# Four U fetches of the next tile put between the last four V fetches of a tile, in a two-layer trunk with product-key experts

## The chip, the cores and the metric

One core of a Trainium2 chip runs the whole program in one launch. The metric is the time of the device in microseconds. The engines are named as in the profile: PE (TensorE, matmuls), PEld (its weight loads), DVE (VectorE), ACT (ScalarE), POOL (GpSimd) and SP (SyncE). DMA transfers are issued by SP, ACT and POOL and carried by the core's 16 DMA engines.

## The reference

The input is 256 tokens of 1024 float32 numbers, and there are two layers. Each layer has four kinds of mixers between an input and an output projection, and behind them the expert part that this case is about:

```python
def _peer(h, w_q, sub_keys, exp_u, exp_v):
    ...
        q = (xc @ w_q).reshape(PEER_CHUNK, PEER_HEADS, 2, half)
        s = jnp.einsum('thce,cne->thcn', q, sub_keys).astype(jnp.float32)
        sv, si = lax.top_k(s, PEER_TOPK)
        ...
        top, pos = lax.top_k(cand, PEER_TOPK)
        eidx = jnp.take_along_axis(cidx, pos, axis=-1)
        g = jax.nn.softmax(top, axis=-1)
        a = jax.nn.gelu(jnp.einsum('td,thkd->thk', xc, exp_u[eidx]).astype(jnp.float32))
        return jnp.einsum('thk,thkd->td', (g * a).astype(exp_v.dtype), exp_v[eidx])

def reference(x, ...):
    for l in range(DEPTH):
        ...
        x = x + jnp.concatenate([oa, ob, oc, od], axis=-1) @ w_out[l]
        x = x + _peer(_rmsnorm(x, norm_ffn[l]), peer_w_q[l], peer_sub_keys[l], peer_u[l], peer_v[l])
    return _rmsnorm(x, final_norm)
```

So every token picks 16 experts of 16,384 for each of 8 heads, 128 picks in all, and each pick needs a row of U (1024 numbers, for a dot with the token) and a row of V (1024 numbers, to be weighed and summed).

## The kernel before

The 256 tokens are two tiles of 128, one token to a partition. With two layers there are four tiles to work through, in the order (layer, tile) = (0, 0), (0, 1), (1, 0), (1, 1). The picks of a tile are numbered 0 to 127. Pick p of a tile is, for all 128 tokens at once, one indirect DMA that gathers 128 rows of U (line 1599, `fetch_u`) and one that gathers 128 rows of V (line 1608, `fetch_v`). POOL issues all of them, one behind the other.

What happens to a pick: DVE multiplies the U rows with the token's normed vector and sums to a dot (line 1175), ACT makes gelu of it, multiplies by the gate and spreads the weight into a diagonal matrix (lines 565, 570 and 576), and PE multiplies that diagonal with the V rows into two banks of sums, `pe_sum` (line 867; the profile has four matmul records for one pick). Once the last pick is summed, DVE adds the banks to `x` (lines 1204 and 1205, `add_pe_sums`).

Buffers: there are 8 slots for U rows and 8 for V rows (`SLOTS`), pick p uses slot p % 8 of each. `fetch_u` of pick n waits until the dot of pick n - 8 is made (`dot_done`), `fetch_v` until PE has summed pick n - 8 (`pe_summed`). V fetches trail U fetches by four picks (`V_LAG`): behind the U fetch of pick p comes the V fetch of pick p - 4. Behind the U fetch of pick 127 the four V fetches that are left, 124 to 127, come in a row.

The program runs in steps. In a step the picks of one tile (`that`) are worked off while the next tile (`this`) goes through its mixers and its search for experts. The order on each engine is written out by hand: at named points of the next tile's work the list `PACE_BY_POINT` says up to which pick DVE, ACT and PE have to be by then (ACT two picks and PE four behind DVE). At the end of the step DVE searches the first part (two heads, 32 picks) of the next tile's experts and writes their numbers (line 1293, `experts_ready`), then makes the dots up to pick 127, then waits for PE and adds the sums. Then the engines meet: each one waits for the others' `step_done`, and the next step begins. POOL's part of a step is `fetch_until(that, PICKS)`, the rest of the tile's fetches, and then the first 8 U fetches of the next tile, with 4 V fetches between the last of them (`POOL_LEAD` is 8). The next tile's first dot comes on DVE only in the next step.

In the first step there are no picks from before, and in the last step there is no next tile. So there are three steps in which one tile's fetches are followed by those of the next.

The steps' large weights are loaded by SP in pieces of 1 to 1.2 MB, and ACT loads some small ones at a layer's start.

Of the kernel before, what the change touches and what calls it, by code (L numbers as in the profile page):

```python
# [8 lines left out]
def bass_hybrid_trunk_peer(  # L9
# [47 lines left out]
    PICKS = PH * TOPK  # L57
# [11 lines left out]
    V_LAG = 4  # L69
# [99 lines left out]
    with ctx:  # L169
# [145 lines left out]
        def pe_picks_before(n):  # L315

            return n - dve_picks_before(n)
# [36 lines left out]
        def steps_with(which_set):  # L354
# [44 lines left out]
            def step(name, eng, pre, gat, nxt):  # L399
# [8 lines left out]
                if pre:  # L408
# [6 lines left out]
                    this = layer * T + t  # L415
                that = g_layer * T + gt if gat else None
# [1156 lines left out]
                def gpsimd_program(pool):  # L1573
                    G = nc.gpsimd
                    fetched_picks = {that: POOL_LEAD + FIRST if z_kept else POOL_LEAD}

                    placed = []

                    def wait_place(row):


                        if gat or row in placed:
                            return
                        placed.append(row)
                        touched = range(row * D // (KC * WC), ((row + 1) * D - 1) // (KC * WC) + 1)
                        if NW + 1 - RING in touched:
                            pool.wait_ge(s_filled, S_AT["peerq", 1] + 1)
                        elif 2 in touched or 3 in touched:
                            pool.wait_ge(s_filled, S_AT["next z", 7] + 1)
                        elif 0 in touched or 1 in touched:  # L1590
                            pool.wait_ge(s_filled, S_AT["next z", 5] + 1)

                    def fetch_u(tile, p):

                        n, b = tile * PICKS + p, p % SLOTS
                        wait_place(U_AT[b])
                        if n >= SLOTS:
                            pool.wait_ge(dot_done, n - SLOTS + 1)
                        G.indirect_dma_start(rows_uv[:, U_AT[b], :], None, experts_u,  # L1599
                                             bass.IndirectOffsetOnAxis(ap=expert[:, tile % T, p:p + 1], axis=0)).then_inc(u_loaded[b], 16)  # L1600

                    def fetch_v(tile, p):

                        n, b = tile * PICKS + p, p % SLOTS
                        wait_place(V_AT_ROW[b])
                        if n >= SLOTS:
                            pool.wait_ge(pe_summed, pe_picks_before(n - SLOTS) + 1)
                        G.indirect_dma_start(rows_uv[:, V_AT_ROW[b], :], None, experts_v,  # L1608
                                             bass.IndirectOffsetOnAxis(ap=expert[:, tile % T, p:p + 1], axis=0)).then_inc(v_loaded[b], 16)

                    def fetch_until(tile, last):


                        for p in range(fetched_picks.get(tile, 0), last):
                            if p % PART == 0:
                                pool.wait_ge(experts_ready, p // PART if tile == that else parts_before + 1)
                            elif gat is None and p == TOPK:
                                pool.wait_ge(experts_ready, 2)
                            fetch_u(tile, p)
                            if p >= V_LAG:  # L1620
                                fetch_v(tile, p - V_LAG)
                            if p == PICKS - 1:
                                for q in range(PICKS - V_LAG, PICKS):
                                    fetch_v(tile, q)
                        fetched_picks[tile] = max(last, fetched_picks.get(tile, 0))

                    if not pre:
                        fetch_until(that, PICKS)
                        last = slice(T - 1, T)
                        pool.wait_ge(final_ms, 1)  # L1630
                        G.tensor_tensor(rstd[:, last], ms[:, last], half_neg[:, 0:1], ALU.pow).then_inc(final_rstd, 1)
                        return

                    if gat:
                        fetch_until(that, PICKS)
                    fetch_until(this, POOL_LEAD if gat else POOL_LEAD + FIRST)

                {"sync": sync_program, "scalar": scalar_program, "tensor": tensor_program,
# [147 lines left out]
```

## Time and profile before

| | |
|---|---|
| time, median of 3 runs | 1596.01 us (1594.19 to 1599.3) |
| time of the profiled execution | 1593.28 us |
| its span | 1591.4 us |
| DVE busy | 1007.1 us, 63% of the span |
| PE busy | 1316.8 us, 83% |
| ACT busy | 655.4 us, 41% |
| POOL busy | 966.3 us, 61% |
| moved by DMA | 609.45 MB, mean 383 GB/s |
| of these by the gathers of POOL's queue | 536.94 MB |

The time is that of the device for the whole program. The span is from the first to the last instruction in the trace of one execution. An engine's busy time says only how long it had an instruction under way. A row of the timeline gives start, duration, engine, line and operation, the number of instructions merged into it, and in brackets how long the engine had been idle before and what ended that. "Issue to landing" of a DMA is the time from POOL's issue to the arrival of the last byte as its semaphore shows it.

### The profile page before, as it was taken

How to read it: one execution, taken by the hardware profiler on the slowest of the kernel's cores; microseconds unless marked ns; L12 is line 12 of the kernel's file. 1: busy time of each engine (PE TensorE's matmuls, PEld its weight loads, DVE VectorE, ACT ScalarE, POOL GpSimd, SP SyncE). 2: the span in 40 equal slices, each digit the busy share in tenths (PEclk: the TensorE clock that was granted, in tenths of full speed). 3: DMA queues.
4: the chain of work that ended last, by engine and by line, in shares of the span. 5: the costliest groups of instructions: out<-in, count | busy, mean ns of one | idle time of the engine just before them, and what ended most of it. 6: DMA issues, size and time to landing. Idle time of an engine off the chain costs nothing. (4 is left out here: it accounts for less than half of the span.)

```text
span 1591.4 us, 15592 instructions
## 1 busy us (share of the span) xinstructions
PE 1316.8 (83%) x3892; PEld 639.9 (40%) x3892; DVE 1007.1 (63%) x2787; ACT 655.4 (41%) x2062; POOL 966.3 (61%) x1032
## 2 busy tenths in 40 slices
PE   7886898799896987899797897889889777777776
PEld 5554443354442443443253353445345322222222
DVE  1565477768664876668564766756758688446544
ACT  3522444654343435464334433446434343334332
POOL 0006577666664665677565576557757677777772
PEclk9898999899997999999999999999999999999999
DMA  9139999999999999999999999999999999999996
GB/s 368 41 108 400 352 410 409 409 374 407 411 406 406 376 407 411 409 411 408 409 407 408 379 403 410 409 388 409 407 410 409 409 409 409 410 409 409 409 410 275
DMA packets 177288, 609.45 MB, mean 383 GB/s; under 512 B 18352, under 2 KB 19632, under 8 KB 177200
## 3 DMA queue, kind: packets, MB, share of 16 engines
q0 software_dynamic: 147456, 536.94, 85.1%
q1 hardware_dynamic: 27616, 68.88, 11.4%
q10 hardware_dynamic: 2128, 2.65, 0.5%
q8 instruction: 33, 0.54, 0.1%
q14 instruction: 55, 0.45, 0.1%
HBM read 607.34 MB, written 1.05 MB: 382 GB/s over the span
## 5 line engine op out<-in xcount | busy, mean ns | idle before, releaser
L867 PE MATMUL pe_sum<-rows_uv,diag 128*128 128x512 f32 x2040 | 980.4, 620 | 210.2 <-DMA rows_uv<-in_experts_v,expert 144.4
L1175 DVE SCALAR_TENSOR_TENSOR rows_uv<-rows_uv,h_bank 128x1024 f32<-128x1024 f32 x512 | 607.9, 1219 | 287.9 <-DMA rows_uv<-in_experts_u,expert 261.5
L1599 POOL DMA_INDIRECT rows_uv<-in_experts_u,expert x512 | 484.1, 946 | 381.1 <-DVE rows_uv L1175 134.6
L867 PEld LDWEIGHTS pe_sum<-rows_uv,diag 128*128 128x128 f32 x2040 | 375.6, 195 | 758.0 <-issue 609.5
L1608 POOL DMA_INDIRECT rows_uv<-in_experts_v,expert x512 | 481.0, 939 | 222.9 <-issue 126.5
L565 ACT ACTIVATE gelus<-dots 128x1 f32<-128x1 f32 x512 | 101.0, 197 | 392.6 <-DVE rows_uv L1175 390.3
L576 ACT ACTIVATE diag<-id_sb,weights 128x128 f32<-128x128 f32 x510 | 204.8, 402 | 16.7
L570 ACT ACTIVATE weights<-gelus,gate 128x1 f32<-128x1 f32 x512 | 150.7, 294 | 16.7 <-ACT gelus L565 0.2
L988 PE MATMUL s_bank<-ring,hT 128*128 128x308 f32 x320 | 87.8, 429 | 4.9 <-DMA ring<-in_w_in 4.3
L988 PEld LDWEIGHTS s_bank<-ring,hT 128*128 128x128 f32 x320 | 61.7, 194 | 33.5 <-issue 14.2
L1132 PE MATMUL s_bank<-hT,ring 128*128 128x128 f32 x448 | 54.1, 281 | 13.9 <-DMA ring<-in_w_q 13.9
L695 ACT ACTIVATE z<-s_bank,rstd 128x308 f32<-128x308 f32 x26 | 13.4, 516 | 122.2 <-PE s_bank L988 122.2
L1132 PEld LDWEIGHTS s_bank<-hT,ring 128*128 128x128 f32 x448 | 54.1, 198 | 21.3 <-issue 21.3
L824 ACT ACTIVATE scores<-s_bank 128x256 f32<-128x256 f32 x16 | 6.1, 384 | 107.8 <-PE s_bank L1132 107.8
L1400 DVE SCALAR_TENSOR_TENSOR scores<-v_bank,mask_sb 128x512 f32<-128x512 f32 (+1 forms) x30 | 17.5, 585 | 48.1 <-PE v_bank L953 47.7
L1112 PE MATMUL v_bank<-ring,hT 128*128 128x512 f32 x96 | 43.2, 592 | 0.0
L1238 DVE MAX8 topk<-z 128x8 f32<-128x128 f32 x128 | 28.0, 279 | 23.4 <-ACT z L830 23.1
L1175 DVE DVE_READ_ACCUMULATOR rows_uv<-rows_uv,h_bank 128x1 f32 x512 | 42.1, 82 | 0.0
L1342 DVE TENSOR_SCALAR ms<-sumsq 128x1 f32<-128x1 f32 (+2 forms) x29 | 4.6, 159 | 50.8 <-ACT scores L637 45.3
L1240 DVE FIND_INDEX8 top_i<-topk,z 128x8 uint32<-128x128 f32 x128 | 34.2, 285 | 0.0
L565 ACT ACT_TABLE_LOAD x22 | 28.2, 1283 | 0.4
L1361 DVE TENSOR_TENSOR rot<-z,rope_sb 128x64 f32<-128x64 f32 (+1 forms) x12 | 2.5, 207 | 40.2 <-ACT z L695 26.0
(192 smaller groups left out, 884.0 us busy)
## 6 DMA issues: line engine op xcount, KB each, us to landing
ring<-in_w_in SPq DMA_DIRECT2D x20, 1232.0 KB, 13.2
ring<-in_w_q SPq DMA_DIRECT2D x14, 1024.0 KB, 11.7
ring<-in_w_out SPq DMA_DIRECT2D x12, 1024.0 KB, 10.4
rows_uv<-in_experts_u,expert POOLq DMA_INDIRECT x512, 13.2
rows_uv<-in_experts_v,expert POOLq DMA_INDIRECT x512, 13.5
rows_uv<-in_w_in SPq DMA_DIRECT2D x4, 1232.0 KB, 14.2
rows_uv<-in_w_out SPq DMA_DIRECT2D x3, 1024.0 KB, 15.0
z<-in_ffn_gains SPq DMA_DIRECT2D x4, 512.0 KB, 6.9
```

The source lines that it names most:

```text
L565: A.activation(gelus[:, p:p + 1], dots[:, p:p + 1], ACT.Gelu_apprx_tanh).then_inc(dot_gelud, 1)
L570: A.activation(weights[:, p:p + 1], gelus[:, p:p + 1], ACT.Copy, scale=gate[:, tile % T, h, k:k + 1]).then_inc(weight_made, 1)
L576: A.activation(diag[:, i % DIAGS, :], id_sb[:, :], ACT.Copy, scale=weights[:, p:p + 1]).then_inc(diag_made, 1)
L867: last = nc.tensor.matmul(pe_sum[c][:, :], diag[:, i % DIAGS, :], rows_uv[:, V_AT_ROW[p % SLOTS], c * CH:(c + 1) * CH], start=(p == 0), st ...
L988: last = nc.tensor.matmul(bank[:, 0:WC], left[:, k, :], chunks[k // KH][:, k % KH, c % 2 * WC:c % 2 * WC + WC], start=(k == 0), stop=(k == ...
L1112: last = nc.tensor.matmul(banks[c][:, :], hT[:, 2 * i + k, :], chunk[:, k, c * CH:(c + 1) * CH], start=(i == k == 0), stop=(i == 3 and k = ...
L1132: last = nc.tensor.matmul(bank[:, i * P:(i + 1) * P], chunks[k // KH][:, k % KH, n * P:(n + 1) * P], hT[:, k, :], start=(k == 0), stop=(k ...
L1175: V.scalar_tensor_tensor(rows_uv[:, U_AT[b], :], rows_uv[:, U_AT[b], :], 1.0, h2_bank[:, :], ALU.mult, ALU.mult, accum_out=dots[:, p:p + 1 ...
L1238: ins = V.max(vals[:, part], src)
L1240: ins = V.max_index(numbers[:, part], vals[:, part], src)
L1599: G.indirect_dma_start(rows_uv[:, U_AT[b], :], None, experts_u, bass.IndirectOffsetOnAxis(ap=expert[:, tile % T, p:p + 1], axis=0)).then_i ...
L1608: G.indirect_dma_start(rows_uv[:, V_AT_ROW[b], :], None, experts_v, bass.IndirectOffsetOnAxis(ap=expert[:, tile % T, p:p + 1], axis=0)).th ...
```

## The change

The four V fetches that are left behind the U fetch of pick 127 are no longer issued in a row, except in the last step, which has no next tile. In their place the next tile's first four U fetches and the four V fetches alternate, U first. Each keeps its own waits, and POOL still issues them in one order: `fetch_u` of the next tile's pick 0 waits for the expert numbers (`experts_ready`) and for the dot of pick 120, and the V fetch of pick 124 is behind it. After these eight the order is that of before.

```diff
@@ -1619,7 +1619,7 @@
                             fetch_u(tile, p)
                             if p >= V_LAG:
                                 fetch_v(tile, p - V_LAG)
-                            if p == PICKS - 1:
+                            if p == PICKS - 1 and not pre:
                                 for q in range(PICKS - V_LAG, PICKS):
                                     fetch_v(tile, q)
                         fetched_picks[tile] = max(last, fetched_picks.get(tile, 0))
@@ -1632,7 +1632,11 @@
                         return
 
                     if gat:
+
                         fetch_until(that, PICKS)
+                        for p in range(V_LAG):
+                            fetch_until(this, p + 1)
+                            fetch_v(that, PICKS - V_LAG + p)
                     fetch_until(this, POOL_LEAD if gat else POOL_LEAD + FIRST)
```

## Rows read from the trace of the kernel before

**Rows 1.** The page: span, and throughput in 40 equal slices of it

```profile
span 1591.4 us, 15592 instructions
...
GB/s 368 41 108 400 352 410 409 409 374 407 411 406 406 376 407 411 409 411 408 409 407 408 379 403 410 409 388 409 407 410 409 409 409 409 410 409 409 409 410 275
```

**Rows 2.** The waits: engine, line, what it waited for, total us, times, longest

```profile
DVE rows_uv L1175 <- DMA rows_uv<-in_experts_u,expert: 261.5, 180, 3.8
```

**Rows 3.** The timeline of POOL at the first end

```profile
474.13 0.94 POOL L1608 DMA_INDIRECT rows_uv<-in_experts_v,expert  x1 [0.30 <-issue]
...
483.85 0.93 POOL L1608 DMA_INDIRECT rows_uv<-in_experts_v,expert  x1 [3.82 <-PE pe_sum L867]
485.09 0.94 POOL L1599 DMA_INDIRECT rows_uv<-in_experts_u,expert  x1 [0.30 <-issue]
...
498.75 0.94 POOL L1608 DMA_INDIRECT rows_uv<-in_experts_v,expert  x1 [0.31 <-PE pe_sum L867]
506.01 0.94 POOL L1599 DMA_INDIRECT rows_uv<-in_experts_u,expert  x1 [6.32 <-DVE rows_uv L1175]
```

**Rows 4.** Four windows: length, busy us of each engine, clock, DMA share, GB/s

```profile
498.00:502.00 4.00, 4.00 (x10) 1.52 (x8) 0.00 (x0) 0.00 (x0) 1.38 (x2) 1.00 1.03 411
518.00:538.00 20.00, 17.93 (x51) 9.25 (x50) 19.28 (x58) 10.39 (x28) 12.62 (x14) 1.00 0.95 345
898.00:918.00 20.00, 17.49 (x51) 9.30 (x50) 18.87 (x54) 10.39 (x28) 13.54 (x14) 1.00 0.96 342
1257.00:1297.00 40.00, 30.89 (x60) 11.65 (x60) 37.39 (x120) 19.45 (x59) 28.06 (x30) 0.91 1.02 407
```

**Rows 5.** The timeline of DVE at the first end

```profile
465.98 0.24 DVE L1293 TENSOR_SCALAR expert<-topk,lay 128x32 uint32<-128x32 f32 x1
...
472.54 1.22 DVE L1175 SCALAR_TENSOR_TENSOR rows_uv<-rows_uv,h_bank 128x1024 f32<-128x1024 f32 x1
...
478.83 1.22 DVE L1175 SCALAR_TENSOR_TENSOR rows_uv<-rows_uv,h_bank 128x1024 f32<-128x1024 f32 x1 [2.79 <-DMA rows_uv<-in_experts_u,expert]
...
502.13 0.69 DVE L1204 TENSOR_TENSOR x<-x,pe_sum 128x512 f32<-128x512 f32 x1 [9.03 <-PE pe_sum L867]
...
503.98 1.22 DVE L1175 SCALAR_TENSOR_TENSOR rows_uv<-rows_uv,h_bank 128x1024 f32<-128x1024 f32 x1 [0.44 <-DVE x L1205]
```

**Rows 6.** The timeline of PE at the first end, and at the second

```profile
493.27 8.82 PE L867 MATMUL pe_sum<-rows_uv,diag 128*128 128x512 f32 x20 [0.52 <-DMA rows_uv<-in_experts_v,expert]
...
860.97 3.40 PE L867 MATMUL pe_sum<-rows_uv,diag 128*128 128x512 f32 x4 [2.26 <-DMA rows_uv<-in_experts_v,expert]
...
873.79 1.95 PE L867 MATMUL pe_sum<-rows_uv,diag 128*128 128x512 f32 x4 [0.61 <-DMA rows_uv<-in_experts_v,expert]
876.35 8.82 PE L867 MATMUL pe_sum<-rows_uv,diag 128*128 128x512 f32 x20 [0.61 <-DMA rows_uv<-in_experts_v,expert]
```

**Rows 7.** The timeline of POOL at the second end

```profile
864.64 0.93 POOL L1608 DMA_INDIRECT rows_uv<-in_experts_v,expert  x1 [4.73 <-PE pe_sum L867]
867.54 0.94 POOL L1608 DMA_INDIRECT rows_uv<-in_experts_v,expert  x1 [1.96 <-PE pe_sum L867]
```

**Rows 8.** Four single fetches, from issue to landing

```profile
L1608 POOL DMA_INDIRECT rows_uv<-in_experts_v,expert x1: 932/932/932, 483.9 to 483.9; - x1
...
DMA to landing us min/median/max: 14.4/14.4/14.4
...
L1599 POOL DMA_INDIRECT rows_uv<-in_experts_u,expert x1: 936/936/936, 520.5 to 520.5; - x1
...
DMA to landing us min/median/max: 5.1/5.1/5.1
...
L1599 POOL DMA_INDIRECT rows_uv<-in_experts_u,expert x1: 934/934/934, 899.4 to 899.4; - x1
...
DMA to landing us min/median/max: 6.1/6.1/6.1
...
L1599 POOL DMA_INDIRECT rows_uv<-in_experts_u,expert x1: 936/936/936, 1264.0 to 1264.0; - x1
...
DMA to landing us min/median/max: 8.6/8.6/8.6
```

## The prediction

> Names used below: u127 is the fetch of the U rows of a tile's last pick, v127 that of its V rows, u0' and v0' those of the next tile's first pick. End 1, end 2 and end 3 are the three places where one tile's picks give way to the next one's (about 503, 886 and 1254 us). The change acts at these three and nowhere else.
>
> **What bounds the kernel now.** I read the page first. Its throughput line stands at 400 GB/s and over in most slices from the sixth to the last but one, and about 409 is the most that it shows [rows 1]. The chain of waits says the same from the other side: DVE, which makes the dots, waited 261.5 us for U rows that had not landed [rows 2]. So the DMA engines set the pace, and the kernel gets longer by any time in which they lack work, and by nothing else that I can see. One fetch is 128 rows of 4096 B, 524,288 B, which is 1.28 us at 410 GB/s. POOL needs 1.24 us per issue (483.85 to 485.09) [rows 3], only 0.04 us less. Once the queue has run dry, POOL refills it very slowly.
>
> Second, windows around the ends, to see where the engines lack work. Right up to the tile's end they don't: 411 GB/s at 498 to 502 us. The rate falls behind the first two ends, to 345 GB/s at 518 to 538 us and to 342 at 898 to 918 [rows 4]. Against 409 that is 20 x (1 - 345/409) = 3.1 us missing behind end 1 and 3.3 us behind end 2. Behind end 3 it is 407 over the 40 us from 1257.
>
> Third, the stretch around end 1 on POOL, DVE and PE. POOL issues v123 at 474.13, waits 3.82 us for PE to free a slot, issues v127 at 483.85, u0' at 485.09, and has u7' and v3' out at 498.75. Then every slot of U is full and it stands until 506.01, when the first dot of the next tile frees one [rows 3]. DVE begins that dot at 503.98, because before it come the add of PE's sums at 502.13 (after 9.03 us of waiting for PE) and the end of the step [rows 5]. PE's last group starts with v123 at 493.27 and takes 8.82 us for 20 matmul records, 4 for each of five picks [rows 6]. So the order is: last V rows land, PE sums them, DVE adds, all engines meet, DVE frees a slot, POOL issues again. This chain decides when the queue gets new work.
>
> **The change, part by part.** It adds no instruction and no byte. It moves four U fetches (u0' to u3') ahead of v124 to v127, one each.
>
> *The waits of the moved fetches.* u0' now has to wait, with v124 to v127 behind it in POOL's order, for the next tile's first expert numbers and for the dot of pick 120. The numbers are written at 465.98, before v123 is even issued; the dot of pick 120 begins at 472.54 and that of pick 123 at 478.83 [rows 5]. With 1.24 us per issue u0' would go out at 475.4, v124 at 476.6, u1' at 477.9, v125 at 479.1, u2' at 480.3, v126 at 481.6, u3' at 482.8 and v127 at 484.1, against 483.85 before. All dots are made in time. I cost these waits at 0; what hides them is that v127 had to wait 3.82 us for PE anyway. At end 2 it is the same: v126 and v127 went out at 864.64 and 867.54 after waits of 4.73 and 1.96 us [rows 7]. At end 3 POOL has no such hole, so v127 goes out 4 x 1.24 = 5.0 us later.
>
> *Where the V rows land.* v127 landed 14.4 us after its issue, at 498.3 [rows 8]. Ten fetches or so stand ahead of a new one. Four more ahead of it cost 4 x 1.28 = 5.1 us, however early POOL was. Of v124, v125 and v126 it is one, two and three rows. So the five last V rows land 2.56 us apart where they landed 1.28 us apart.
>
> *PE.* Before, PE was the slower one there: five picks back to back, 8.82 us. Where V rows come 2.56 us apart, each pick takes 1.95 to 1.96 us and PE waits 0.61 us for the next: the groups at 873.79 and 876.35 start 2.56 us apart [rows 6]. Now v123 starts when it did (nothing ahead of it has moved), v127 starts 4 x 2.56 = 10.24 us later and takes 1.96: 12.20 us in place of 8.82. The tile's sums are ready **3.4 us later**, and with them the add, the meeting of the engines, the first dot of the next tile and POOL's next issue. The group of 8.82 us is the same at all three ends, so it is 3.4 us at each. What was saved by having u0' to u3' early is nothing: at the meeting 8 U and 4 V fetches of the next tile are out in either order, and no dot of them can be made before it.
>
> *What 3.4 us cost.* That depends on how long the queue still is when POOL comes back. I read it from the time to landing of the U fetch that POOL issues after its waits for a dot. The one at 520.5 took 5.1 us, the one at 899.4 took 6.1, the one at 1264.0 took 8.6 [rows 8]. I take 5.1 as a fetch that finds an empty queue and 6.1 as one that finds hardly more. End 1 has no slack, so all 3.4 us are idle time of the DMA engines. End 2 has 0 to 1.0 us, so it costs 2.4 to 3.4, and I take 2.9. End 3 has 2.5 to 3.5 us, so it costs 0 to 0.9, and I take 0.4. From that point on DVE is all but full with the next tile's own work and its dots (19.28 and 18.87 of the 20 us in the two dips [rows 4]), so it doesn't make the delay good.
>
> Sum: 3.4 + 2.9 + 0.4 = **6.7 us**, between 5.8 and 7.7. Against the profiled execution (1593.28 us, span 1591.4) that is 1600.0. The median of the runs shown is 2.7 us above that execution, so I forecast 1596.0 + 6.7 = **1602.7 us**, slower by 0.42%.
>
> The same step by the Trainium skill: "DMA: Bandwidth & Descriptors", section "Anatomy of one DMA", puts a DMA that POOL issues at about 2.0 us plus its bytes over 436 GB/s. By that figure, as an estimate, a fetch would take 1.20 us of the engines in place of the 1.28 read here, PE would end 8 x 1.20 + 1.96 - 8.82 = 2.7 us later, and an empty queue would be left behind in 3.2 us, not 5.1. End 3 would then be free and the sum about 5 us. The row at 520.5 has the longer time, so my sum stays with it.
>
> *PE's clock.* With waits between the last picks PE may be granted less clock. Just ahead, at 860.97, a pick took 3.40 us in place of 1.95 [rows 6]. If v127's did so, each end would be 1.45 us later still, 4.3 us over three. The picks at 873.79 and 876.35 have the same 0.6 us of waiting as the new ones and ran in 1.95, so I take 0 and keep 4.3 for the range.
>
> **The rivals.**
>
> *A. POOL's hole is what counts, and the kernel gets faster.* At ends 1 and 2 POOL stood 3.82 and 4.73 us waiting for PE [rows 3, 7], and the change puts useful issues there. If the queue were nearly empty at these points, those 8.6 us would be new transfers in idle time, and the V rows would be delayed by little. Then 1596.0 - 8.6 = 1587.4. It decides once v127 lands about 5 to 6 us after its issue; it takes 14.4 [rows 8]. The engines moved 411 GB/s through the stretch [rows 4]. For it speaks only that other executions may have a shorter queue. The same page of the Trainium skill, in "Rules for kernel authors", says to issue a DMA early and wait on it late, and taken alone that rule gives this rival's sign for the four U fetches. 6 in 100.
>
> *B. The delay is hidden anyway, in part or in full.* The next tile's start may have slack that I don't see: the dips still have 84% of the full rate, so not every late issue is a lost one. Then only end 1, or half of each, costs: 3.4 us, 1599.4. With full cover it is 1596.0. Against it stands that POOL waits for DVE there, and DVE is full. 30 in 100 for the two, most of it for the half.
>
> *C. The delay is larger.* End 3 has no slack either and the clock falls: 3 x (3.4 + 1.45) = 14.6 us, 1610.6. Against it speak the 8.6 us at 1264.0 and the two picks at 1.95. 9 in 100.
>
> *D. The change doesn't do what it says,* because u0' waits and pushes v124 back by more than a row. It decides once the expert numbers come later than v123's issue, and they are 8.1 us ahead of it at end 1. It would add what they are late to the 3.4 us. I put it into C.
>
> **How the numbers follow.** My forecast (5.8 to 7.7 us) has 55 in 100, A 6, B 30, C 9. 0.3% is 4.8 us, about what a measurement of this kernel can tell from no change. The forecast and C lie above it, so slower has 0.64; B lies within it, 0.30; A is faster, 0.06. The range runs from 1596 (B with full cover) to 1610 (C nearly whole); it leaves out A and little of C. The forecast's own range is 1601.8 to 1603.7.
>
> **What would show it in the profile after.** POOL's order u127, v123, u0', v124 and so on, u0' with no wait for the expert numbers, v127 issued at about 484 and landed about 19 us later, at 503. PE's last five picks apart, each after about 0.6 us of waiting for V rows, and ended 12.2 us after v123's start. DVE's add at end 1 at about 505.5. A POOL wait of about 13 us in place of 6.3, as it comes to its end earlier and the first dot later. A longer dip of throughput behind ends 1 and 2, and hardly one behind end 3. The step boundaries would stand at about 507, 893 and 1264. I'm wrong if PE's last sums are no later (then the landing order isn't the issue order), or if they are and the dips don't grow (then the queue was longer than the times to landing tell).

## The result, and the profile after

The change makes the kernel slower: 1601.13 us (median of 6 runs, 1599.3 to 1605.65) against 1595.68 us before (median of 6, 1589.96 to 1599.3). The ratio is 1.0044, 95% interval 1.003 to 1.0057, or 7.0 us (4.8 to 9.1); the two medians alone differ by 5.5. The profiled execution of the changed kernel happens to be the longest of its six, 1605.65 us with a span of 1603.8; that of before was 1593.28. So the 12.4 us between these two spans are not the size of the change. The traces are read for where things happen, the medians for how much they cost.

The page of the changed kernel, for [rows 1]: the number of instructions and the bytes are the same, and six of the 40 slices are below 409 where before they were less so or not at all (354, 333, 359, 390, 397 and 393, before 376, 379, 388, 407, 409 and 410).

```profile
span 1603.8 us, 15592 instructions
...
GB/s 368 46 101 396 348 411 409 409 394 407 410 406 399 354 408 411 409 411 407 410 407 408 333 405 409 400 359 390 408 410 410 397 393 410 409 409 410 409 409 303
DMA packets 177288, 609.45 MB, mean 380 GB/s; under 512 B 18352, under 2 KB 19632, under 8 KB 177200
```

The waits over the whole span, for [rows 2]. DVE's wait for U rows has hardly changed. POOL's wait for a dot and DVE's wait for PE ahead of the add have grown. Before:

```profile
POOL rows_uv L1599 <- DVE rows_uv L1175: 134.6, 87, 6.7
...
DVE x L1204 <- PE pe_sum L867: 27.1, 3, 9.0
```

And after:

```profile
DVE rows_uv L1175 <- DMA rows_uv<-in_experts_u,expert: 264.6, 180, 3.8
POOL rows_uv L1599 <- DVE rows_uv L1175: 155.9, 98, 12.9
...
DVE x L1204 <- PE pe_sum L867: 37.2, 3, 12.4
```

The timeline of POOL at end 1, for [rows 3]. The rows shown are u127, v123, u0', v124, u1', v125, u2', v126, u3', v127, then v3' and u8':

```profile
470.78 0.94 POOL L1599 DMA_INDIRECT rows_uv<-in_experts_u,expert  x1 [1.53 <-DVE rows_uv L1175]
472.02 0.94 POOL L1608 DMA_INDIRECT rows_uv<-in_experts_v,expert  x1 [0.30 <-DVE rows_uv L1175]
473.26 0.94 POOL L1599 DMA_INDIRECT rows_uv<-in_experts_u,expert  x1 [0.30 <-issue]
474.51 0.93 POOL L1608 DMA_INDIRECT rows_uv<-in_experts_v,expert  x1 [0.30 <-issue]
475.75 0.94 POOL L1599 DMA_INDIRECT rows_uv<-in_experts_u,expert  x1 [0.31 <-issue]
476.99 0.94 POOL L1608 DMA_INDIRECT rows_uv<-in_experts_v,expert  x1 [0.30 <-issue]
478.23 0.94 POOL L1599 DMA_INDIRECT rows_uv<-in_experts_u,expert  x1 [0.31 <-issue]
480.64 0.94 POOL L1608 DMA_INDIRECT rows_uv<-in_experts_v,expert  x1 [1.47 <-PE pe_sum L867]
481.88 0.94 POOL L1599 DMA_INDIRECT rows_uv<-in_experts_u,expert  x1 [0.30 <-issue]
483.59 0.94 POOL L1608 DMA_INDIRECT rows_uv<-in_experts_v,expert  x1 [0.77 <-PE pe_sum L867]
...
494.72 0.94 POOL L1608 DMA_INDIRECT rows_uv<-in_experts_v,expert  x1 [0.37 <-PE pe_sum L867]
508.59 0.93 POOL L1599 DMA_INDIRECT rows_uv<-in_experts_u,expert  x1 [12.94 <-DVE rows_uv L1175]
```

u0' waits for nothing but POOL itself. Of POOL's hole of 3.82 us waits of 1.47 and 0.77 us are left. v127 goes out at 483.59, where it went out at 483.85, with four U fetches ahead of it; counted from PE's start on v123 in each trace (492.49 and 493.27) that is 0.5 us later. And it lands later by more than that, for it stands behind them (the fetch issued at 483.6, for the first fetch of [rows 8]):

```profile
L1608 POOL DMA_INDIRECT rows_uv<-in_experts_v,expert x1: 936/936/936, 483.6 to 483.6; - x1
DMA to landing us min/median/max: 19.0/19.0/19.0
```

PE and then DVE at the same end, for [rows 6] and [rows 5]. PE sums v123 at 492.49 and then waits 0.6 us for each V row, where before five picks were one group of 8.82 us. The add starts 12.2 us behind v123 in place of 8.9:

```profile
492.49 1.95 PE L867 MATMUL pe_sum<-rows_uv,diag 128*128 128x512 f32 x4 [0.59 <-DMA rows_uv<-in_experts_v,expert]
495.06 1.95 PE L867 MATMUL pe_sum<-rows_uv,diag 128*128 128x512 f32 x4 [0.61 <-DMA rows_uv<-in_experts_v,expert]
497.61 1.96 PE L867 MATMUL pe_sum<-rows_uv,diag 128*128 128x512 f32 x4 [0.59 <-DMA rows_uv<-in_experts_v,expert]
500.17 1.96 PE L867 MATMUL pe_sum<-rows_uv,diag 128*128 128x512 f32 x4 [0.61 <-DMA rows_uv<-in_experts_v,expert]
502.72 1.95 PE L867 MATMUL pe_sum<-rows_uv,diag 128*128 128x512 f32 x4 [0.59 <-DMA rows_uv<-in_experts_v,expert]
```

```profile
465.30 0.24 DVE L1293 TENSOR_SCALAR expert<-topk,lay 128x32 uint32<-128x32 f32 x1
...
504.72 0.69 DVE L1204 TENSOR_TENSOR x<-x,pe_sum 128x512 f32<-128x512 f32 x1 [12.39 <-PE pe_sum L867]
...
506.56 1.22 DVE L1175 SCALAR_TENSOR_TENSOR rows_uv<-rows_uv,h_bank 128x1024 f32<-128x1024 f32 x1 [0.44 <-DVE x L1205]
```

Throughput behind the ends, for [rows 4], now in windows that begin at the add, so that the two kernels can be laid side by side: 39 us behind end 1 and end 2, 40 behind end 3. First before:

```profile
502.10:541.10 39.00, 28.54 (x78) 14.98 (x79) 30.67 (x107) 16.49 (x48) 20.73 (x22) 0.87 0.99 374
885.20:924.20 39.00, 32.66 (x86) 16.53 (x87) 34.61 (x118) 18.11 (x54) 22.21 (x24) 0.91 0.99 374
...
1253.50:1293.50 40.00, 27.98 (x54) 10.69 (x55) 38.24 (x120) 18.71 (x55) 25.59 (x28) 0.91 1.03 408
```

And after:

```profile
504.70:543.70 39.00, 28.18 (x78) 14.84 (x79) 30.68 (x107) 16.50 (x48) 20.75 (x22) 0.87 0.93 343
891.90:930.90 39.00, 30.80 (x84) 15.39 (x84) 32.93 (x116) 16.59 (x48) 21.06 (x22) 0.96 0.91 330
...
1268.30:1308.30 40.00, 26.88 (x53) 10.88 (x54) 38.24 (x120) 18.71 (x56) 25.38 (x27) 0.91 1.01 391
```

DVE did the same work in the first window (30.67 and 30.68 us), and the engines moved 31 GB/s less in it. Against 409 GB/s the missing time grows from 39 x 35/409 = 3.3 us to 6.3 behind end 1, from 3.3 to 7.5 behind end 2, and from 0.1 to 1.8 behind end 3. These are losses of the mean rate; how far they are losses of time is a question for the experiments.

### The profile page after: what moved, and what is told of

Its sections match the earlier page's. It is cut to its first block and busy times, and to the rows that moved or that the text cites. A ratio compares the mean times of both kernels' runs of the same rounds, so it can differ in the third digit from the quotient of the medians.

```text
span 1603.8 us, 15592 instructions
## 1 busy us (share of the span) xinstructions
PE 1324.4 (83%) x3892; PEld 642.6 (40%) x3892; DVE 1007.4 (63%) x2787; ACT 656.0 (41%) x2062; POOL 965.6 (60%) x1032
## 5 line engine op out<-in xcount | busy, mean ns | idle before, releaser
L576 ACT ACTIVATE diag<-id_sb,weights 128x128 f32<-128x128 f32 x510 | 204.8, 401 | 16.7
L570 ACT ACTIVATE weights<-gelus,gate 128x1 f32<-128x1 f32 x512 | 150.6, 294 | 16.7 <-ACT gelus L565 0.2
```

Of the source, the lines that this page charges most:

```text
L570: A.activation(weights[:, p:p + 1], gelus[:, p:p + 1], ACT.Copy, scale=gate[:, tile % T, h, k:k + 1]).then_inc(weight_made, 1)
L576: A.activation(diag[:, i % DIAGS, :], id_sb[:, :], ACT.Copy, scale=weights[:, p:p + 1]).then_inc(diag_made, 1)
```

## The experiments

The theory is the chain of the prediction: the last V rows land late, PE's last sum, the add and the next step are late, and the DMA engines then lack work. Eleven kernels were run beside the kernel before. Times are medians in us, and ratios are with their 95% interval. "Add later by" is how much longer DVE waited for PE at the end of a tile, with DVE's own additions to it; in the last four rows, other than that of the block, it is counted from the landing of v127 to the add.

```text
                                 add later by    median   before   ratio (interval)
changed kernel                   3.4, 3 ends     1601.13  1595.68  1.0044 (1.003  to 1.0057)
one U fetch ahead                0               1594.19  1594.63  0.9998 (0.9985 to 1.0011)
two U fetches ahead              0.8             1595.42  1594.63  1.0006 (0.999  to 1.0022)
four DVE operations ahead of add 3.5             1601.42  1594.63  1.0042 (1.0027 to 1.0056)
nine                             7.2             1610.35  1594.63  1.0109 (1.0088 to 1.013)
change at end 1 only             3.4             1599.32  1594.49  1.0027 (1.0016 to 1.0038)
change at end 2 only             3.4             1597.12  1594.49  1.0011 (0.9998 to 1.0024)
change at end 3 only             3.4             1595.47  1594.49  0.9998 (0.9988 to 1.0008)
V fetches in pairs               -1.0, end 1     1595.14  1594.49  0.9997 (0.9986 to 1.0009)
four U in one block ahead        6.4, 7.0, 6.3   1610.02  1595.13  1.0087 (1.0069 to 1.0105)
DVE sums two of the picks        -2.4, end 1     1595.05  1595.13  1.0003 (0.9991 to 1.0015)
both of these                    -2.5, end 1     1595.39  1595.13  1.0003 (0.9993 to 1.0013)
```

**How many U fetches stand ahead of v127.** The first kernel puts u0' in front of v127 alone:

```diff
+                        early = 1
                         for p in range(V_LAG):
-                            fetch_until(this, p + 1)
+                            if p >= V_LAG - early:
+                                fetch_until(this, p - (V_LAG - early) + 1)
                             fetch_v(that, PICKS - V_LAG + p)
```

Expected:

> One U fetch of the next tile is put in front of the tile's last V fetch, in place of four in front of four. Theory (the last V rows land late, PE's last sum and so the next step are late, DMA engines then lack work): v127 lands one row, 1.28 us, later, 6.4 us behind v123. PE, at 1.96 us for the first pick and 8.82 for five in a row, is still the slower one: 6.4 + 1.96 = 8.4 is less than 8.82. So the add at the tile's end stays where it was (9.0 us of waiting for PE at each end) and the time is that of before, 0 within 2 us. Rival 1 (each U fetch that is put ahead costs its share, by slots, queue or POOL's waits): a quarter of what the whole change costs, +1.4 us, with the add up to 1.28 us later. Rival 2 (the expert numbers or dots hold POOL up, and one such fetch is enough for it): most of the cost, +4 us or more.

Measured 0.9998: no change. PE's last group, from its timeline, is again 20 records in 8.82 us, with v127 landing a row later inside it:

```profile
490.60 8.82 PE L867 MATMUL pe_sum<-rows_uv,diag 128*128 128x512 f32 x20 [0.60 <-DMA rows_uv<-in_experts_v,expert]
```

The theory holds, and neither rival does at its own size: rival 2 is out, and for rival 1 (+1.4 us) the add, which has not moved, says more than the time, whose interval reaches to +1.8 us. The next kernel has `early = 2`:

> Two U fetches of the next tile, one in front of each of the last two V fetches. Theory: v127 lands 6 rows, 7.7 us, behind v123, PE ends 7.7 + 1.96 = 9.6 us behind it in place of 8.82, so DVE waits 9.8 us for PE at each end in place of 9.0, and the time is 0 to 1.5 us above before: the start of the next step moves by less than the slack that the queue had (about 1 us at the first end). Rival 1: half of the whole change's cost, +2.7 us, and DVE's wait up to 2.6 us longer. Rival 2: as the whole change, +5.5.

Measured 1.0006, and DVE waited 9.84, 9.83 and 9.84 us for PE at the three ends in place of 9.03. PE's timeline shows the second of the two rows coming too late for PE, 16 records in a row and then a wait:

```profile
488.54 7.11 PE L867 MATMUL pe_sum<-rows_uv,diag 128*128 128x512 f32 x16 [0.59 <-DMA rows_uv<-in_experts_v,expert]
496.23 1.96 PE L867 MATMUL pe_sum<-rows_uv,diag 128*128 128x512 f32 x4 [0.59 <-DMA rows_uv<-in_experts_v,expert]
```

The add is 0.8 us later, as expected, and not 2.6. The time alone would not part the theory from rival 1, as its interval reaches from -1.6 to +3.5 us. So not each moved fetch makes the add late, but only those by which v127 lands later than PE can take it.

**Only the delay, without the order.** The order of the fetches is that of before, and DVE is made late by itself:

```diff
                         dve.wait_ge(pe_summed, pe_picks_before((that + 1) * PICKS))
+                        own.link(V.memset(flat_topk[:, 0:512], 0.0), vector_step)
+                        for _ in range(4):
+                            own.link(V.tensor_tensor(flat_topk[:, 0:512], flat_topk[:, 0:512], flat_topk[:, 0:512], ALU.mult), vector_step)
                         own.link(V.tensor_tensor(x[:, gt, 0:CH], x[:, gt, 0:CH], pe_sum[0][:, :], ALU.add), vector_step)
```

> The order of the fetches is that of before. Behind the wait for PE's last sum and ahead of DVE's add stand a memset and four multiplications of a free 128x512 buffer, one waiting for the other, about 3.2 us at each of the three ends; the outputs are unchanged. Theory: only the lateness of the next step costs, so this kernel has the cost of the change without its order of fetches: +4.5 to +7 us, the first U fetch of the new step 3.2 us later, the dips of throughput behind ends 1 and 2 at about 314 and 336 GB/s over 23 us, those of the changed kernel. Rival 1 and rival 2 (the cost comes from the order of the fetches or from POOL's waits in it): 0 to 1 us, since DVE was idle there.

Measured 1.0042, the ratio of the changed kernel (1.0044). DVE's timeline at end 1 shows the delay, 502.91 to 506.33, 3.4 us, and 0.13 more of waiting than before:

```profile
502.91 0.48 DVE L1204 MEMSET topk<- 128x512 f32 x1 [9.16 <-PE pe_sum L867]
503.43 2.87 DVE L1206 TENSOR_TENSOR topk<-topk 128x512 f32<-128x512 f32 x4
506.33 0.69 DVE L1207 TENSOR_TENSOR x<-x,pe_sum 128x512 f32<-128x512 f32 x1
```

Its windows behind the three ends read 339, 330 and 382 GB/s, near those of the changed kernel (343, 330 and 391):

```profile
506.30:545.30 39.00, 29.58 (x78) 15.69 (x79) 30.66 (x107) 16.54 (x48) 20.80 (x22) 0.82 0.92 339
893.50:932.50 39.00, 33.40 (x86) 17.26 (x87) 34.61 (x118) 18.16 (x54) 22.25 (x24) 0.87 0.90 330
1268.20:1308.20 40.00, 28.19 (x53) 11.56 (x54) 38.24 (x120) 18.71 (x55) 25.39 (x27) 0.83 0.99 382
```

The expectation had 314 and 336 GB/s for 23 us of the two dips. From 16 to 39 us behind the add the trace has 311 and 354, and that of the changed kernel 315 and 356, so the two kernels agree and the figure for end 2 was wrong for both.

This is the main result: a late add costs as much as the whole change does, within the intervals, with the fetches in their old order. It shows that a late step is enough. It does not show by which path the lateness becomes time: DVE's own work of the step is late as well as POOL's next issue. For the DMA queue speak the deeper dips, and that between them (354 and 333) the slices of the changed kernel's page stand at 407 to 411 GB/s, so the bytes that are missing in a dip are not made up before the next end.

The same with nine operations:

> As the one before, with nine multiplications, about 6.9 us at each end. Theory: once the slack of the queue is used up (about 0.9, 1.9 and 4.4 us at the three ends, taken as the time to landing of the first late U fetch of before less 4.2 us, the least seen in the changed kernel), each further us costs one us at each end: 6.0 + 5.0 + 2.5 = 13.5 us, between 12 and 18, and the third end now costs too. A theory in which the delay is mostly hidden gives less than twice the cost of the one before.

Measured 1.0109, 17.4 us (14.0 to 20.7). From 3.5 to 7.2 us of delay the cost grows by 1.0109 - 1.0042 = 0.67%, 10.7 us, for 3.7 us more at each of three ends, 11.1 us: about one for one over the three together; this kernel does not part them. The first 3.4 to 3.5 us cost about 7, which is two ends' worth. (The intervals of the two ratios leave some 4 us of doubt on the 10.7.) The expectation's range, 12 to 18 us, holds the value; the 13.5 us that its slack per end (0.9, 1.9 and 4.4 us) gave lie below the interval.

**Which end.** The changed kernel with its order at one end only (here the first; `that == 1` and `that == 2` for the others; `early` is used as in the kernels above):

```diff
+                        early = 4 if that == 0 else 0
```

> The change at the first end only (layer 0, tile 0 to tile 1); the other two ends are as before. Theory with the slack per end: the delay is 3.4 us less about 0.9 of slack, +2.5 us. Theory as in the prediction: +3.4. A theory in which the cost is the same at each end: a third, +1.8.

> The change at the second end only. Theory with the slack per end: +1.6 us (3.4 less 1.8). Prediction: +2.4 to +3.4. Same cost at each end: +1.8.

> The change at the third end only. Theory with the slack per end: 0 to +0.4 us, as the queue still holds 8.6 us of work at the first late fetch, 4.4 above the least seen. PE's last sum is still 3.4 us later there (DVE waits 12.4 us in place of 9.0). Same cost at each end: +1.8.

Measured: end 1 +4.3 us (2.6 to 6.1), end 2 +1.8 (-0.3 to 3.8), end 3 -0.3 (-1.9 to 1.3). End 1 costs; its interval holds the prediction's 3.4, and the 2.5 of the slack per end lies just below it. The same cost at each end (+1.8) is out for end 1 and end 3 alike. End 2 by itself can't be told from nothing, nor from 3.4. Together they are 5.7 us (0.36%), in line with the whole change. At end 3 the delay itself is there, as DVE waited 12.39 us for PE, and so is a dip in the windows, which costs nothing in time:

```profile
1257.00:1297.00 40.00, 26.64 (x53) 10.88 (x53) 38.20 (x120) 18.67 (x55) 25.39 (x27) 0.91 0.97 381
```

That is 40 x 28/409 = 2.7 us missing against 409. A dip of the mean rate is thus not the same as lost time.

**All four in one block.**

```diff
                         fetch_until(that, PICKS)
+                        fetch_until(this, V_LAG)
                         for p in range(V_LAG):
-                            fetch_until(this, p + 1)
                             fetch_v(that, PICKS - V_LAG + p)
```

> All four U fetches of the next tile in front of all four V fetches that are left, in place of one in front of each. Theory: v124 to v127 all land four rows later, one directly behind the other. PE sums v123, waits for v124, which lands 5 rows, 6.4 us, behind v123, and has then four picks in a row: 6.4 + 8.82 - 1.8 = 13.4 us from v123's start in place of 8.82 (12.2 in the changed kernel). DVE waits 13.6 us for PE in place of 9.0, 1.2 us more than in the changed kernel, and the time is 1 to 3 us above the changed kernel's, 6.5 to 9 above before. A theory by which only the number of moved fetches counts gives the changed kernel's time, +5.5 to +7.

Measured 1.0087, 13.9 us (11.0 to 16.7), more than expected. DVE waited 15.40, 16.00 and 15.29 us for PE, not 13.6. PE's timeline at end 1 says why:

```profile
498.86 8.80 PE L867 MATMUL pe_sum<-rows_uv,diag 128*128 128x512 f32 x16 [4.45 <-DMA rows_uv<-in_experts_v,expert]
```

16 records took 8.80 us, where they took 7.11 in the kernel with two U fetches ahead. PE had stood 4.45 us. The windows give the granted clock (third number from the end): 0.61 of full speed in the first 4.4 us of that group, so partly at 1.2 GHz in place of 2.4, and 1.00 after it:

```profile
498.80:503.20 4.40, 4.34 (x6) 1.84 (x7) 0.00 (x0) 0.00 (x0) 0.00 (x0) 0.61 1.03 412
503.20:507.70 4.50, 4.46 (x11) 1.71 (x9) 0.00 (x0) 0.00 (x0) 0.00 (x0) 1.00 1.03 409
```

So the cost goes by the size of the delay, and not by how many fetches were moved: the same four fetches, put otherwise, cost twice as much.

**The other direction.** If a late add costs, does an early one gain? Three kernels:

```diff
-                            if p >= V_LAG:
+                            if p >= PICKS - V_LAG:
+                                for q in (2 * p - PICKS, 2 * p - PICKS + 1):
+                                    fetch_v(tile, q)
+                            elif p >= V_LAG:
                                 fetch_v(tile, p - V_LAG)
-                            if p == PICKS - 1:
-                                for q in range(PICKS - V_LAG, PICKS):
-                                    fetch_v(tile, q)
```

> The other direction, at the ends of all four tiles: behind each of the U fetches of picks 124 to 127 come two V fetches (120 and 121, 122 and 123, and so on) in place of one, so that no four V fetches are left for the end. The tile's last fetch is at the same place in the queue. Theory: V rows land more evenly, PE no longer has five picks in a row to do but two, and ends 1.4 us earlier at each end: DVE waits 7.6 us in place of 9.0, and the time is 0 to 3 us below before. Rival: the V fetches wait for slots (PE) and hold the last U fetches up, DVE's last dots are late, and it is slower by 1 us or more.

Measured 0.9997: no change. At end 1 v127 landed at 499.7 (issued 484.84, 14.9 us to landing) and the add began at 502.66, 2.9 us behind it in place of 502.13 - 498.25 = 3.9, so only 1.0 us of the 1.4 was won. DVE's wait for PE was 4.24, 3.86 and 3.87 us, not the 7.6 expected: three V fetches more stand ahead of the tile's last U fetch, so DVE's last dot was later too. The second one lets DVE sum two of the picks at each tile's end:

```diff
-        DVE_PICKS = (TILES * PICKS - 3, TILES * PICKS - 1)
+        DVE_PICKS = tuple(tile * PICKS + q for tile in range(TILES) for q in (PICKS - 3, PICKS - 1))
...
+                        for q in DVE_PICKS[0:2]:
+                            sum_pick(that, q)
+                        dve.wait_ge(dve_summed, dve_picks_before((that + 1) * PICKS))
                         dve.wait_ge(pe_summed, pe_picks_before((that + 1) * PICKS))
...
-                        if n >= SLOTS:
+                        if n - SLOTS in DVE_PICKS:
+                            pool.wait_ge(dve_summed, dve_picks_before(n - SLOTS) + 1)
+                        elif n >= SLOTS:
                             pool.wait_ge(pe_summed, pe_picks_before(n - SLOTS) + 1)
```

> Order of fetches as before. At each tile's end DVE, which waits 9 us there, weighs and adds the V rows of picks 125 and 127 itself (one operation of 1.2 us each), which before only the last tile does; PE has three of the last five picks. Theory: the last V row lands 5.1 us behind v123's start, DVE needs 1.2 us for it, so the add starts 6.5 to 7 us behind v123's start in place of 8.8, the next step 2 us earlier at three ends. The dips behind ends 1 and 2 shrink by that much, end 3 gives nothing: -3 to -4 us. Rival (earlier is of no use, as the dips have another cause than the step's start): 0.

Measured 1.0003 (-1.4 to +2.4 us): the expected -3 to -4 is out. The delay was indeed cut, as the add began 1.45 us behind v127's landing, 2.4 us earlier than before. The windows from 16 to 39 us behind the add are, before at end 1, and then with DVE's sums at ends 1 and 2:

```profile
518.10:541.10 23.00, 20.93 (x62) 11.32 (x61) 19.82 (x61) 10.81 (x29) 15.11 (x16) 1.00 0.96 355
```

```profile
514.60:537.60 23.00, 20.54 (x61) 11.07 (x60) 19.73 (x59) 10.90 (x29) 15.21 (x16) 1.00 1.02 404
897.60:920.60 23.00, 20.49 (x57) 10.18 (x56) 19.74 (x58) 10.61 (x29) 15.11 (x17) 1.00 0.99 364
```

The dip behind end 1 was filled, that behind end 2 hardly (361 before). But from the add of end 1 to that of end 2 it was 383.0 us, and before 383.1. The third puts both together:

> As the one before, and the V fetches of the last picks in pairs behind the last four U fetches. The last V row lands at the same time and DVE sums it, so the theory gives the same time as the one before within 1 us; if the U row of pick 127 is now so late that its dot and weight come after its V row, it is up to 1 us slower than that.

Measured 1.0003, the same as the one before. At end 1 v127 was issued at 481.53 and landed 15.1 us later, at 496.6, and the add began at 498.01, 1.4 us behind it. None of the kernels beats the kernel before.

Why the early start gains nothing is not settled. One number gives a hint. Between the landing of v127 of one tile and that of the next, 256 fetches land, 134.2 MB. The whole traffic in that stretch, from the DMA view, is 155.23 MB before and 156.13 MB with DVE's sums:

```profile
DMA packets 45598, 155.23 MB, mean 405 GB/s; under 512 B 4608, under 2 KB 5120, under 8 KB 45577
...
q0 software_dynamic: 37017, 134.80, 88.5%
```

```profile
DMA packets 45846, 156.13 MB, mean 408 GB/s; under 512 B 4637, under 2 KB 5149, under 8 KB 45825
...
q0 software_dynamic: 37265, 135.69, 88.9%
```

All of the 0.9 MB more (1.7 fetches) is in POOL's queue, q0, that of the gathers. As 256 fetches landed in either stretch, these bytes belong to fetches that had not landed at its end, or that had been moved in part before its start in the kernel before. A guess that would fit is that the 16 DMA engines are not all equally far in the queue, and that a landing goes by the one that is furthest behind. Then the mean rate can dip or fill with no effect on the time. No row and no run here parts the 16 engines, so this is not shown.

## Why the prediction was right

The forecast was +6.7 us, 1602.7 us; measured were 1601.13 us and, by the ratio, +7.0 us (4.8 to 9.1). The mechanism is right up to the late step, and the sum of what lateness costs is in part luck, as said below. Step by step:

- *The waits of the moved fetches cost nothing.* Right. u0' waited for nothing, and the expert numbers were 8 us ahead of it (465.30 and 473.26).
- *v127 goes out at about the same time and lands 5.1 us later.* Right for ends 1 and 2: at end 1 it went out 0.5 us later, counted from PE's start on v123, and took 19.0 us to landing against 14.4, expected 19. At end 3 it went out 5.0 us later behind v123 than before (1244.65 to 1254.59, before 1232.89 to 1237.86), also as forecast, and took 11.5 us to landing, before 11.7.
- *PE ends 12.2 us behind v123's start, each end 3.4 us later.* Right: DVE's wait went from 9.03 to 12.39, 12.41 and 12.39 us. PE's clock did not fall there (rival C): it was 1.00 from 492.5 to 504.7 us, and all the last picks took 1.95 or 1.96 us. Where PE stood 4.45 us, in the block kernel, it did.
- *POOL then waits about 13 us.* Right, 12.94.
- *The delay costs 3.4, 2.9 and 0.4 us.* The forecast's values lie within the intervals of the three kernels: end 1 pays and end 3 doesn't. That end 2 pays is not shown by its own kernel (-0.3 to 3.8 us), only made likely by the whole change. The way to these values was less good, and that their sum came out near 7.0 is in part luck. I took 5.1 us as the time of a fetch that finds an empty queue. The changed kernel shows 4.2 at the same place behind end 1 (issued at 523.1), 4.3 behind end 2 and 5.3 behind end 3. With 4.2 the same rule would have given 2.5 + 1.5 + 0 = 4.0 us, less than the interval. It also gave too little for the longer delay. So the time to landing tells which end has slack, and not to the microsecond how much. And the premise behind the term, that the kernel gets longer by any time in which the DMA engines lack work, doesn't hold if that time is read from the mean rate: behind end 3 a dip of 2.7 us cost -1.9 to 1.3, and filling the dip behind end 1 with DVE's sums gained nothing.
- *The step boundaries at about 507, 893 and 1264.* The next tile's first dot was at 506.56, 893.70 and 1270.10. The third is 6 us off. From the second add to the third it took 376.4 us, before 368.3, and 3.7 of the 8.1 us lie in a dip at 1002 to 1092 us (383 GB/s, before 400 in the stretch that answers to it). That stretch varies by itself: in kernels whose end 2 and end 3 are those of before the time was 370.7 (one U fetch ahead, end 1 only). The trace of before is at the short side, that of after at the long one.
- *Rivals B and C.* B's 3.4 us lie below the interval, and C's 14.6 above it; the clock did not fall, and no cost was seen at the third end.
- *Rival A, a gain from POOL's hole.* The hole was mostly filled, but there was no gain. The rival needed a queue that is nearly empty, and v127 took 14.4 us to land before and 19.0 after; what was put in ahead of it made it late.

What would not have been forecast right by the same reasoning is a gain. I would have said, and did say of DVE's sums, that an earlier add pays back at the same rate. It doesn't.

The Trainium skill's figure ("DMA: Bandwidth & Descriptors", "Anatomy of one DMA") does not agree with the fetch rate here, as V rows with one U fetch between them landed 2.56 us apart, 1.28 each and not 1.20. On the time of a fetch that finds an empty queue, an estimate of 3.2 us by that page of the Trainium skill, the least seen is 4.2 at these places. The prediction's "about 5 us" by that page is summed wrongly: with 3.2 us for an empty queue, ends 1 and 2 would have 1.9 and 2.9 us of slack against 2.7 of delay, which leaves 0.8 us in all, as an estimate, and lies far below the interval.

## What to carry to other kernels

In a queue that is served in order and is full, an issue slot is not free because the issuer was waiting: what is put in ahead delays all behind it by its transfer time. So before a prefetch is put among the last loads of a stage, ask who waits for the last of them, and put it behind. And count the consumer in: one row ahead cost nothing that was measured, since PE was slower than the loads just there, and four made the sums 3.4 us later at each end and the kernel 0.44% slower.

To price a delay of a stage's start, make it alone (a few idle operations in front of it) and look at the time; the mean rate of the DMA engines alone tells neither where it costs nor how much.

## What the hardware showed that I had not expected

- The mean rate of the DMA engines and the time part ways in both directions: 2.7 us of rate missing behind end 3 cost -1.9 to 1.3 us, and a dip filled from 355 to 404 GB/s over 23 us gained nothing (-1.4 to +2.4 us).
- After 4.45 us without a matmul PE did the next 16 records in 8.80 us, and in 9.39 at end 2, in place of 7.11. The granted clock was 0.61 at first. With waits of 0.6 us between groups of four it kept its speed, 1.95 us a group at a clock of 1.00.
